# Chunkwise activation sums behind the up pairs, and eight PSUM banks for the up tiles of a decoder FFN

### Which function is being tuned?

```python
def _layer(x, ...):
    z = x @ w_in                       # 2048 -> 3584: attention, gated conv, pooling
    ...
    x = _ln(DEEPNORM_ALPHA * x + mix, ln1_g, ln1_b)
    # ConvFFN, D_FF = 5632
    up_ext = jnp.concatenate([ffn_prev, x @ w_up], 1)     # 2048 -> 2 * 5632
    hc = _dwconv3(up_ext, ffn_conv_w)                     # causal, width 3
    g, val = jnp.split(hc, 2, -1)
    f = (jax.nn.silu(g) * val) @ w_down                   # 5632 -> 2048
    return _ln(DEEPNORM_ALPHA * x + f, ln2_g, ln2_b), ...
```

### What was edited?

Three things change. The sums of activations are taken on VectorE alone, chunk by chunk: from the seventh pair of a block on, each pair is followed by the five sums of the chunk that it completes, and the matmuls wait for their chunk's sum. `T7` changes its sign, and so does its sum of weights; `W2` becomes two instructions. On odd cores the sample columns, which are known later, get their sums in one step `ssum` behind the block. From the fifth pair of a layer's FFN to its last pair the up tiles go round eight banks. On odd cores the limits between the token groups move from 512 and 883 to 514 and 884, and the groups of the pair become 370 columns wide, from 371.

```diff
     if half:
-        mid = (512 + nt) // 2
-        g0 = [(128, 512), (512, mid), (mid, nt)]
+        g0 = [(128, 514), (514, 884), (884, nt)]
...
-    def token_sums(l, b, part):
-        for name in part:
-            step("tsum", l=l, b=b, j=name)
+    def token_sums(l, b, p):
+        if p >= KB:
+            step("tsum", l=l, b=b, j=p - KB)
...
                 jj = NFIRST
+                ctr["ring"] = 8
             for p in range(jj, JBS[b]):
                 sl = get(("up", l, PR0[b] + p))
                 for gi in range(3):
                     up(l, b, p, sl, gi)
                 release()
+                if b < 3:
+                    token_sums(l, b, p)
...
             if b < 3:
-                token_sums(l, b, ["T6", "T1"])
+                if half:
+                    step("ssum", l=l, b=b)
                 for p in range(2):
                     sl = get(("up", l, PR0[b + 1] + p))
                     for gi in range(3):
                         up(l, b + 1, p, sl, gi)
-                        if p == 0:
-                            token_sums(l, b, (["T7"], ["T4"], ["T3"])[gi])
-                        elif gi == 0:
+                        if p == 1 and gi == 0:
                             weight_sums(l, b, 0, ["W1", "W2", "W3"])
...
+        ctr["ring"] = 4
         dense_ln(l, 2, [("dl", l, i) for i in range(4)], "dl", l == 1)
...
-        elif s.kind == "tsum" and s.j in ("T7", "T4", "T3"):
+        elif s.kind == "tsum":
+            b, k = s.b, s.j
+            (lo0, _), (lo1, hi1) = core.pair(l)
+            m = min(hi1, NP) - lo1
+            b11, b12, b21, b22 = (x[:, 0, :] for x in core.quarters(l, b, k, 1, 0, m))
+            t1, t6, t7 = (core.tsum(name, k, 1, 0, m)[:, 0, :] for name in ("T1", "T6", "T7"))
+            w.wait_ge(K.vev, ("h", l, b, KB + k, geo.PAIR[1]))
+            e.tensor_tensor(out=t6, in0=b11, in1=b12, op=ALU.add).then_inc(*K.vev.did(("T6", l, b, k)))
+            e.tensor_tensor(out=t7, in0=b21, in1=b22, op=ALU.add).then_inc(*K.vev.did(("T7", l, b, k)))
+            e.tensor_tensor(out=t1, in0=b11, in1=b22, op=ALU.add).then_inc(*K.vev.did(("T1", l, b, k)))
+            w.wait_ge(K.vev, ("T6", l, b, k))
+            e.tensor_tensor(out=b12, in0=b12, in1=b22, op=ALU.subtract).then_inc(*K.vev.did(("T3", l, b, k)))
+            w.wait_ge(K.vev, ("T7", l, b, k))
+            e.tensor_tensor(out=b21, in0=b21, in1=b11, op=ALU.subtract).then_inc(*K.vev.did(("T4", l, b, k)))
+        elif s.kind == "ssum":
...
-                if s.j == "T7":
-                    ts = e.scalar_tensor_tensor(out=core.tsum("T7", l, at, n), in0=b21, scalar=-1.0, in1=b22, op0=ALU.mult, op1=ALU.subtract)
-                elif s.j == "T4":
-                    ts = e.tensor_tensor(out=b21, in0=b21, in1=b11, op=ALU.subtract)
-                else:
-                    ts = e.tensor_tensor(out=b12, in0=b12, in1=b22, op=ALU.subtract)
-            ts.then_inc(*K.vev.did((s.j, l, b)))
...
-        elif s.kind == "tsum" and s.j in ("T6", "T1"):
-            b = s.b
-            w.wait_ge(K.vev, ("h", l, b, 2 * KB - 1, geo.PAIR[1]))
-            w.wait_ge(K.vev, ("sffn", l, b))
-            for at, n in core.runs(b):
-                b11, b12, b21, b22 = (core.half_h(l, b, kh, g, at, n) for kh in range(2) for g in range(2))
-                ts = e.tensor_tensor(out=core.tsum(s.j, l, at, n), in0=b11, in1=b12 if s.j == "T6" else b22, op=ALU.add)
-            ts.then_inc(*K.gts.did((s.j, l, b)))
```

More of the change, by code:

```diff
@@ L44, in geometry @@
     if half:
-        mid = (512 + nt) // 2
-        g0 = [(128, 512), (512, mid), (mid, nt)]
-        g1 = [(256, 512)] + g0[1:]
-        return Geo(h, nm, h + nm, nt, 128, 0, [g0, g1], g0 + [(0, 128)], [[(0, 512)] + g0[1:], [(128, 512)] + g0[1:]], (1, 2), 0)
+        g0 = [(128, 514), (514, 884), (884, nt)]
+        g1 = [(256, 514)] + g0[1:]
+        return Geo(h, nm, h + nm, nt, 128, 0, [g0, g1], g0 + [(0, 128)], [[(0, 512), (512, 884)] + g0[2:], [(128, 514)] + g0[1:]], (1, 2), 0)
     g = [(256, 640), (640, 1024), (1024, nt)]
@@ L55 @@
 XTW = max(g.NT - g.XB for g in GEO)
-XGW = [384, 384, max(g.NT - g.GRP[0][2][0] for g in GEO), 128]
+XGW = [max(g.GRP[0][i][1] - g.GRP[0][i][0] for g in GEO) for i in range(3)] + [128]
 NSLOT = 4
@@ L108, in __getattr__ @@
         return lambda *a, **k: self
-ONES = "tile att sums aev aatt aln vev vatt vln gwin gv0 gln gts gws".split()
+ONES = "tile att sums aev aatt aln vev vatt vln gwin gv0 gln gws".split()
 SIXTEENS = ("ident sk skd prat dtab kcT veff vrow pw cw psc stc stp lnp fcw stf spill oconv opool oks offno").split()
@@ L781, in runs, with quarters, tsum @@
             at += n
[L783 to L792, removed]
+    def quarters(self, l, b, at, n, c0, c1):
+        (lo0, _), (lo1, _) = self.pair(l)
+        for half in range(2):
+            c = SLOTS[b][half * KB + at]
+            for lo in (lo0 - self.geo.BASE, lo1 - self.geo.BASE):
+                yield self.M.H[:, c:c + n, lo + c0:lo + c1]
+    def tsum(self, name, at, n, c0, c1):
+        return self.M.TS[:, ("T1", "T6", "T7").index(name), at:at + n, c0:c1]
     def w1(self, b):
@@ L930, in tensor_program @@
                 w.wait_ge(*s.free)
+            if half:
+                w.wait_ge(K.vev, ("ssum", l, b))
             for k in range(KB):
@@ L934, in tensor_program @@
                     w.wait_ge(*core.slab_ready(sl, k))
-                    w.wait_ge(K.vev, ("T3", l, b))
+                    w.wait_ge(K.vev, ("T3", l, b, k))
                     lhsT, rhs = core.weights(sl, k, 0, 128), core.H(k1, lo1, hi1)
@@ L942, in tensor_program @@
                     w.wait_ge(*core.slab_ready(sl, KB + k))
-                    w.wait_ge(K.vev, ("T4", l, b))
+                    w.wait_ge(K.vev, ("T4", l, b, k))
                     lhsT, rhs = core.weights(sl, KB + k, 128, 128), core.H(k2, lo0, hi0)
@@ L947, in tensor_program @@
                     w.wait_ge(K.vev, ("h", l, b, KB + k, core.geo.PAIR[1]))
-                    w.wait_ge(K.vev, ("sffn", l, b))
                     lhsT, rhs = core.w1(b)[:, k, 0:128], core.H(k2, lo1, hi1)
                 elif s.j == "M7":
-                    w.wait_ge(K.gws, ("W2", l, b, i))
-                    w.wait_ge(K.vev, ("T7", l, b))
-                    lhsT, rhs = core.w2()[:, 1, k, :], core.tsum("T7", l, k, 1)[:, 0, :]
+                    w.wait_ge(K.gws, ("S7", l, b, i))
+                    w.wait_ge(K.vev, ("T7", l, b, k))
+                    lhsT, rhs = core.w2()[:, 1, k, :], core.tsum("T7", k, 1, 0, n)[:, 0, :]
                 elif s.j == "M6":
-                    w.wait_ge(K.gws, ("W2", l, b, i))
-                    w.wait_ge(K.gts, ("T6", l, b))
-                    lhsT, rhs = core.w2()[:, 0, k, :], core.tsum("T6", l, k, 1)[:, 0, :]
+                    w.wait_ge(K.gws, ("S6", l, b, i))
+                    w.wait_ge(K.vev, ("T6", l, b, k))
+                    lhsT, rhs = core.w2()[:, 0, k, :], core.tsum("T6", k, 1, 0, n)[:, 0, :]
                 else:
                     w.wait_ge(K.gws, ("W3", l, b, i))
-                    w.wait_ge(K.gts, ("T1", l, b))
-                    lhsT, rhs = core.w3()[:, k, :], core.tsum("T1", l, k, 1)[:, 0, :]
+                    w.wait_ge(K.vev, ("T1", l, b, k))
+                    lhsT, rhs = core.w3()[:, k, :], core.tsum("T1", k, 1, 0, n)[:, 0, :]
                 mm = e.matmul(PSB[s.bank][:, 0:n], lhsT=lhsT, rhs=rhs, start=(k == 0), stop=(k == KB - 1))
@@ L1405, in vector_program @@
             b = s.b
-            w.wait_ge(K.vev, ("h", l, b, 2 * KB - 1, geo.PAIR[1]))
+            (lo0, hi0), (lo1, _) = core.pair(l)
+            c0, c1 = NP - lo1, hi0 - lo0
             w.wait_ge(K.vev, ("sffn", l, b))
[L1408 to L1412, removed]
-            for at, n in core.runs(b):
-                b11, b12, b21, b22 = (core.half_h(l, b, kh, g, at, n) for kh in range(2) for g in range(2))
-                if s.j == "T7":
-                    ts = e.scalar_tensor_tensor(out=core.tsum("T7", l, at, n), in0=b21, scalar=-1.0, in1=b22, op0=ALU.mult, op1=ALU.subtract)
-                elif s.j == "T4":
-                    ts = e.tensor_tensor(out=b21, in0=b21, in1=b11, op=ALU.subtract)
-                else:
-                    ts = e.tensor_tensor(out=b12, in0=b12, in1=b22, op=ALU.subtract)
@@ L1421, in vector_program @@
-            ts.then_inc(*K.vev.did((s.j, l, b)))
+            for at, r in core.runs(b):
+                b11, b12, b21, b22 = core.quarters(l, b, at, r, c0, c1)
+                t1, t6, t7 = (core.tsum(name, at, r, c0, c1) for name in ("T1", "T6", "T7"))
+                e.tensor_tensor(out=t6, in0=b11, in1=b12, op=ALU.add).then_inc(*K.vev.did(("ss6", l, b, at)))
+                e.tensor_tensor(out=t7, in0=b21, in1=b22, op=ALU.add).then_inc(*K.vev.did(("ss7", l, b, at)))
+                e.tensor_tensor(out=t1, in0=b11, in1=b22, op=ALU.add)
+                w.wait_ge(K.vev, ("ss6", l, b, at))
+                e.tensor_tensor(out=b12, in0=b12, in1=b22, op=ALU.subtract)
```

(10 more changed lines are left out.)

### What did one profiled run look like?

The page is one execution under the profiler, slowest core; times in us unless marked ns, Lnnn a source line. Parts: engine busy times, 40 slices in busy tenths (PEclk is TensorE's granted clock), DMA queues, the critical chain, the costliest instruction groups (busy, mean ns, idle before and its releaser), DMA issues.

```text
span 2825.6 us, 51545 instructions; the slowest of 8 cores (2810.8 to 2825.6 us)
## 1 busy us (share of the span) xinstructions
PE 2694.8 (95%) x18140; PEld 1698.3 (60%) x18140; DVE 1724.5 (61%) x3395; ACT 963.6 (34%) x2048; POOL 832.9 (29%) x890
## 2 busy tenths in 40 slices
PE   5999999998999899989999999999989999998996
PEld 2655655665666566656655656656656656665763
DVE  0266448557655765576563574575686578558656
ACT  1466027441033103310355672274411320331137
POOL 1131036104400440044054301361053026005416
PEclk9999999999999999999999999999999999999998
DMA  9622723433533253325329426335435425443542
GB/s 129 136 46 46 198 46 61 91 71 64 94 65 66 48 93 65 67 50 90 65 42 216 91 47 165 79 61 100 83 66 101 76 50 96 81 74 62 93 75 116
DMA packets 81830, 237.72 MB, mean 84 GB/s; under 512 B 11386, under 2 KB 25986, under 8 KB 81026
## 3 DMA queue, kind: packets, MB, share of 16 engines
q0 software_dynamic: 63200, 191.02, 38.6%
q1 hardware_dynamic: 18370, 43.33, 4.6%
HBM read 407.56 MB, written 20.19 MB: 151 GB/s over the span
## 4 chain that ended last, share of the span: by engine, by line
PE 84%; DVE 6%; issue 4%; ACT 3%; DMA 1%; POOL 1%; DVEq 0%; ACTq 0%; POOLq 0%
PE ps L865 52%; PE ps L962 11%; PE ps L922 8%; PE ps L901 4%; PE ps L910 4%; DVE tsum L1416 1%; DVE scr L1488 1%; PE ps L880 1%; DVE scr L1491 1%; PE ps L998 1%; DMA X<-xg 1%; ACT X L1208 1%; PE ps L979 1%; PE ps L1023 1%; PE ps L1029 0%
## 5 line engine op out<-in xcount | busy, mean ns | idle before, releaser
L865 PE MATMUL ps<-X,slab 128*128 128x373 bf16 (+6 forms) x10944 | 1712.0, 318 | 75.8 <-DVE scr L1491 31.8
L865 PEld LDWEIGHTS ps<-X,slab 128*128 128x128 bf16 x10944 | 1063.9, 98 | 707.5 <-issue 124.7
L1146 ACT ACTIVATE scr<-ps,fcw_s 128x371 f32<-128x371 f32 (+3 forms) x528 | 288.9, 553 | 913.5 <-PE ps L865 912.9
L1488 DVE SCALAR_TENSOR_TENSOR scr<-ps,fcw_s,scr 128x371 f32<-128x371 f32 (+3 forms) x528 | 307.6, 583 | 344.1 <-ACT scr L1146 343.3
L1491 DVE SCALAR_TENSOR_TENSOR scr<-ps,fcw_s,scr 128x371 f32<-128x371 f32 (+3 forms) x528 | 308.8, 585 | 55.4 <-DVE scr L1488 0.5
L1457 DVE TENSOR_TENSOR xT<-xT,ps 128x742 f32<-128x742 f32 x288 | 260.2, 925 | 72.4 <-PE ps L962 62.9
L922 PE MATMUL ps<-H,slab 128*128 128x384 bf16 (+2 forms) x1920 | 285.3, 305 | 1.5 <-DVE xT L1462 1.5
L1624 POOL DMA_DIRECT2D slab<-w_up x88 | 47.9, 544 | 738.4 <-PE ps L865 684.3
L922 PEld LDWEIGHTS ps<-H,slab 128*128 128x128 bf16 x1920 | 185.5, 98 | 90.9 <-issue 6.1
L1688 POOL TENSOR_TENSOR rstd<-slab 128x1536 bf16<-128x1536 bf16 x48 | 173.8, 3620 | 172.0 <-PE ps L962 172.0
L1498 DVE TENSOR_TENSOR H<-scr 128x367 bf16<-128x367 f32 (+3 forms) x264 | 161.7, 612 | 99.7 <-ACT scr L1164 71.0
(11 more groups left out here) (195 smaller groups left out, 2188.7 us busy)
## 6 DMA issues: line engine op xcount, KB each, us to landing
slab<-w_up POOLq DMA_DIRECT2D x176, 512.0 KB, 7.1
slab<-w_dn POOLq DMA_DIRECT2D x96, 384.0 KB, 5.9
slab<-w_in POOLq DMA_DIRECT2D x56, 512.0 KB, 10.3
slab<-w_o POOLq DMA_DIRECT2D x32, 512.0 KB, 7.8
xT<-xr SPq DMA_DIRECT2D x16, 563.0 KB, 16.9
slab<-w_dl POOLq DMA_DIRECT2D x16, 512.0 KB, 7.3
xT<-spill SPq DMA_DIRECT2D x16, 499.0 KB, 15.2
spill<-xT SPq DMA_DIRECT2D x2, 2968.0 KB, 18.3
```

The source lines that it names most:

```text
L865: mm = e.matmul(PSB[s.bank][:, 0:n], lhsT=core.weights(s.slab, k, s.mcol * 128, 128), rhs=core.X(k, s.lo, s.hi), start=(k == 0), stop=(k = ...
L1146: e.activation(out=M.scr[s.buf][:, 0:m], in_=PSB[s.bank][:, 0:m], func=AF.Copy, scale=core.fcw(l, PR0[s.b] + s.j + s.t * NPAIR, 0)).then_i ...
L1488: e.scalar_tensor_tensor(out=cvt[:, 0:m], in0=ps[:, 1:1 + m], scalar=core.fcw(l, tix, 1), in1=cvt[:, 0:m], op0=ALU.mult, op1=ALU.add).then ...
```

### How long did it take before?

| what | value |
|---|---|
| median of three runs | 2831.08 us (2826.76 to 3040.34) |
| profiled execution | 2827.17 us |
| span of the slowest core, core 7 | 2825.6 us |
| span of the fastest cores, 0 and 2 | 2810.8 us |
| TensorE busy, core 7 | 2694.8 us (95%) |
| VectorE busy | 1724.5 us (61%) |
| ScalarE, GpSimd busy | 963.6 us (34%), 832.9 us (29%) |

### What happened to the run time?

The kernel now needs 2.5% less time.

The changed kernel takes 2759.32 us (median of four runs, 2756.94 to 3168.8) against 2831.99 us before. The ratio is 0.9747, with a 95% interval from 0.9724 to 0.9769: 72 us, or 2.5%, less. The profiled execution took 2760.44 us; the spans of its odd cores are 2754.4 to 2758.9 us and of its even cores 2742.1 to 2743.7 us, some 65 to 72 us less than before on either kind.

The account below looks back on a forecast made before the run. TensorE was taken to bound the kernel, losing time where blocks end. 47 us of waits and 22 us of slow clock, 69 us, less 2 us for new waits, took 2831 to 2764 us, range 2750 to 2786 us.

Parts of the forecast that it names:

- The mechanism that it named: At block ends, VectorE's sum over a whole block, 6.67 us in one piece, delays emptying the up tiles' banks; TensorE waits.
- The sum: Over the six block ends, 47 us of waits plus 22 us of clock, 69 us, less 2 us: 2764 us.
- 47 us of waits: TensorE's waits at the six block ends, about 8 us each, nearly all to be given back.
- 22 us of slow clock: Matmuls at half clock after long waits at the six ends: 26 us lost, 22 counted since some falls in idle time.
- 2 us for new waits: Allowance, anywhere in the changed kernel, for small new waits, taken off the 69 us saved.
- The price of the new sums: Behind each pair, five one-chunk sums of 366 to 384 columns: 0.35 us each, under 2 us for a pair.
- The way to a slower kernel: Sums between evictions of 36 pairs hold TensorE 3 us each, adding 108 us: 2870 us; slower by over 2%: chance 0.02.
- The limits: The new column limits between token groups were to leave the number of columns as it was.
- GpSimd loses its sums, which were not on the path.: GpSimd's sums of activations go away; they were taken not to be on the path, and no time was counted.
- the 69 us: Total saving forecast at the six block ends: 47 us of waits and 22 us of clock.
- The second wait: Down projection's first product at a block's end waits 3.50 us more for a bank, behind evictions left by further sums.
- cover for bursts: Eight banks for the up tiles were to cover a pair's burst of sums and also the samples' step.

### Why was the prediction right, and where two of its steps were not?

The forecast was 2764 us, 2750 to 2786; measured were 2759.32 us. The mechanism that it named, sums on VectorE that hold up the emptying of PSUM, was the main cause; two steps around it were wrong.

**The main cause.** The sums of activations stood all behind a block's last pair, in the queue of VectorE, which also empties the up tiles' banks. It was late through the two pairs ahead of the down projection, and TensorE waited for it, then ran at half clock for a while: at the first block's end 3.80 us, then 16 matmuls in 5 us. The change puts the sums behind six pairs in which VectorE has time to spare. With the changed kernel's own short sums moved back behind the last pair, and nothing else changed, the kernel took 2807.6 and 2809.4 us: 48 to 50 us of the 72 are the placing. (VectorE was then 11.7 us late at a block's end, 3.9 us of it in a product that waited for GpSimd's sums of weights.)

**The sum.** It counted 47 us of waits and 22 us of slow clock, less 2 us for new waits. Core 7 shows 44 us of waits and 23 us of clock less (or, by TensorE's own rows, 42.1 us of idle and 25.7 us of busy time). Both terms were read from the stretches in which a block ends, and hardly anything new came in their place: 1.5 us of waits at six ends.

**The price of the new sums.** Estimated were 0.35 us for a sum, under 2 us for a pair; measured 343 to 350 ns and, since a sum starts 0.26 us behind the one before, 1.4 us. TensorE does not wait at any of the 36 chunks, also with four banks. The way to a slower kernel, in which the sums would hold it up by 3 us in each pair, did not come about.

**The limits.** That the new limits between the token groups leave things as they were is right: with the old ones the changed kernel took 2758.97 us.

**The step that failed: "GpSimd loses its sums, which were not on the path."** They were on it, through VectorE. While GpSimd made its two sums, in 8.6 us, VectorE's product of gate and value took 1.45 us instead of 0.56, and, once T7 was a plain addition, that addition of 2226 columns 5.52 us instead of 1.31. With these two sums moved to VectorE, still behind the block, the kernel fell from 2822.5 to 2810.5 us. That is part of the 69 us rather than beside them, so the forecast time did not suffer.

**The second wait was given the wrong reason.** The prediction had evictions left behind by the sums hold up the first product of the down projection. That is half of it: in layer 0 a ring of four gives the last up tile and that product the same bank, so that it waits for this tile's own eviction also when VectorE is in time. With the new sums on four banks the wait is still 2.6 us at each of layer 0's three ends, and the kernel takes 2773.81 us. The eight banks were counted as cover for bursts; what they brought, 14.5 us, is to a good part this bank, by the three waits that go with it; no run moved this bank alone. As cover they do little: eight banks on the kernel before gave 13 us, since VectorE was just as late and TensorE met it later; the idle time at the second and third end of layer 0 was halved, but in layer 1 the first product then waited up to 9.7 us.

**The parts in a row**, as ratios to the kernel before: T7 as a plain addition, with `W2` in two instructions, 0.9966; with T6 and T1 on VectorE too 0.9925; chunk by chunk behind the later pairs, with the new limits, 0.9805; with eight banks 0.9747. Times 2831 us these steps are 10, 12, 34 and 16 us. The parts depend on each other, and another order would give other numbers; the placing is 34 us with four banks (there together with the cutting into chunks) and 48 to 50 us with eight.

### What carries over to other kernels?

Work that an engine does in one piece at a stage's end, beside its duty of emptying PSUM, goes behind the steps that complete its inputs, where that engine has idle time; more banks mostly delay the wait for such a burst. Look which bank the first tile of the next stage takes, and which tile left it last. Two engines that share the sums of one tensor can be slower than one, so compare the mean time of one form of instruction with and without its neighbour's work beside it.

### What did the runs show of the hardware that was not expected?

VectorE's instructions with two inputs in SBUF and GpSimd's sums held each other up. A product of 386 columns, which takes 0.56 us alone, took 4.42 us, from 655.33 to 659.75 us, while GpSimd ran three sums back to back from 654.49 to 659.33 us (the run with the short sums at the end); in the changed kernel one took 2.87 us in the same way, without harm, because VectorE was not late. The Trainium skill, "SBUF — State Buffer", "Who interferes with whom", says that a VectorE instruction with two SBUF inputs contends with a GpSimd instruction that reads SBUF, and under "SBUF: two separate sides" that the one that starts first has the ports for the whole instruction while the other fully blocks. The traces agree that the later one waits, but how long differs. The product of 4.42 us waited through all three of GpSimd's sums, not only to the end of the first. In the kernel with T7 as a plain addition a product got in between two sums that GpSimd made without a pause; the view of these two, core 7, with their shortest, median and longest time in ns:

```profile
L1677 POOL TENSOR_TENSOR tsum<-H x2: 3905/4306/4708, 645.6 to 649.5; 128x2226 bf16<-128x2226 bf16 x2
```

The product began at 648.49 us and ended at 649.94 us, 0.4 us behind the end of the first sum, and the second sum took 4.7 us instead of 3.9. What decides between the two cases stays open. Evictions from PSUM beside the same sums kept their 0.6 us.
